# Delta rule: the norms and turns of queries, keys and values placed among the projection's panels, and the queries' norm factor placed in the output norm

### Which function is being tuned?

```
qkv = silu(causal_dwconv(concat([q, k, v]), gdn_conv_w))        # 3 x 1024 channels, 4 taps
q = l2_normalize(q.reshape(B, S, 8, 128)) * 128 ** -0.5         # x * rsqrt(sum(x * x) + EPS)
k = l2_normalize(k.reshape(B, S, 8, 128))
beta = sigmoid(b_a)
g = -exp(gdn_a_log) * softplus(a_a + gdn_dt_bias)
o_a = gdn_chunked(q, k, v, g, beta)                             # linear in q
o_a = rms_norm(o_a, gdn_norm_w) * silu(z_a)                     # x * rsqrt(mean(x * x) + EPS) * w
```

### Which lines change?

The two narrow panels are multiplied first, and the key panels ahead of those of the queries. Behind each panel its squares are taken by ScalarE, and three panels later summed by one matmul whose 8 columns put the sum into one row of a bank. The keys' inverse norm is made by Ln and Exp on 8 rows, split into three bfloat16 rows, spread by one matmul for each head and multiplied in; then keys and values are turned, behind the panels too. The queries are not multiplied by their norm: their sums are turned to tokens, and `QEPS` = 128 EPS (sum + EPS) takes EPS's place in the root of the output norm, now one activation for each 128 tokens.

```diff
-    columns("gdn_qkv", w_in2, G_Q, 4, 6)
     narrow("gdn_b", w_in2, G_B, 8)
     narrow("gdn_a", w_in2, G_A, 8)
+    def gdn_block(p):
+        return p + 8 if p < 8 else p - 8 if p < 16 else p
+    seg("gdn_qkv", 4, 6, lambda i, j: w_in2[:, :, bass.ds(G_Q + gdn_block(4 * i + j) * P, P)], [8] * 4, P, list(range(4)))
...
+    G_TURNS = [(e, p) for p in range(15, 27) for e in (p - 15, p - 11) if (e < 8 if e == p - 15 else 8 <= e < 16)]
...
+    def gdn_token_dve(dve, st):
+        dve.wait_ge(small_pe, 1)
+        dve.tensor_copy(gs[:, 0:2, :, :].rearrange("p a b c -> p (a b c)"), ps[6][:, 0:64]).then_inc(l2_tok, 1)
+        dve.wait_ge(l2_tok, 1)
+        st.done(dve.tensor_scalar(NGC, GC, -1.0, None, ALU.mult))
+        st.done(dve.tensor_scalar(QEPS, ps[6][:, 64:96].rearrange("p (c h) -> p c h", c=QB), EPS, 128 * EPS, ALU.add, ALU.mult))
+        dve.wait_ge(small_act, 2)
+        st.done(dve.tensor_tensor(BEGC, EGC, BETA, ALU.mult))
+
+    def gdn_token_act(act):
+        act.wait_ge(l2_tok, 1)
+        act.activation(EGC, GC, ACT.Exp).then_inc(small_act, 2)
+
+    def l2_square_act(act, p):
+        if p < 16:
+            if p >= 3:
+                act.wait_ge(l2_mm, p - 2)
+            act.wait_ge(conv_kept, p + 1)
+            act.activation(l2_squares[p % 3], qkv[:, gdn_block(p), :], ACT.Square).then_inc(l2_sq, 1)
+
+    def l2_sum_pe(pe, p):
+
+        row = p % 8
+        pe.wait_ge(l2_sq, p + 1)
+        pe.matmul(ps[6 + p // 8][0:8, :], l2_pick[:, 7 - row:15 - row], l2_squares[p % 3], start=row == 0, stop=row == 7).then_inc(l2_mm, 1)
+
+    def k_inverse_act(act):
+        act.wait_ge(l2_mm, 8)
+        act.activation(k_inverse, ps[6][0:8, :], ACT.Ln, bias=stat[0:8, 95:96]).then_inc(l2_log, 1)
+        act.wait_ge(l2_log, 1)
+        act.activation(k_inverse, k_inverse, ACT.Exp, scale=-0.5).then_inc(l2_inv, 1)
...
+            mm.then_inc(w_used, 1)
+            gdn_behind_pe(pe, p)
+        for p in range(24, 27):
+            gdn_behind_pe(pe, p)
+
+    def gdn_behind_pe(pe, p):
+        if 3 <= p < 19:
+            l2_sum_pe(pe, p - 3)
+        if 13 <= p < 21:
+            e = p - 13
+            if e == 0:
+                pe.wait_ge(row_ready, 1)
+            else:
+                pe.wait_ge(k_normed, e)
+            broadcast_row(pe, ps[6][:, :], row_k, 8, e, SEQ, True, True).then_inc(k_spread, 1)
+        for n, (e, at_panel) in enumerate(G_TURNS):
+            if at_panel == p:
+                if e < 8:
+                    pe.wait_ge(k_normed, e + 1)
+                else:
+                    pe.wait_ge(conv_kept, 8 + e + 1)
+                turn_block_pe(pe, g_turn_in[n], n, 0)
+        if p == 22:
+            small_gdn_pe(pe)
+
+    def gdn_behind_act(act, p):
+        if p == 2:
+            decay_act(act, 0, g_tmp, V_GA, beta_r)
+        for n, (e, at_panel) in enumerate(G_TURNS):
+            if at_panel == p - 1:
+                turn_block_act(act, g_turn_out[n], n, 0)
+        if p == 11:
+            k_inverse_act(act)
+        if p == 19:
+            act.wait_ge(l2_mm, 16)
+            act.activation(q_sums, ps[7][0:8, :], ACT.Copy).then_inc(l2_kept, 1)
+
+    def gdn_behind_dve(dve, st, p):
+        if p == 3:
+            decay_out_dve(dve, st, 0, gc_r, g_tmp, None)
+            dve.sem_inc(small_dve, 1)
+        if p == 5:
+            st.done(split_rows(dve, st, gc_r, row_g, 1.0, row_rest, row_half))
+        if p == 7:
+            dve.wait_ge(row_d, 2)
+            st.done(split_rows(dve, st, beta_r, row_b, 1.0, row_rest, row_half))
+        if p == 11:
+            dve.wait_ge(l2_inv, 1)
+            split_rows(dve, st, k_inverse, row_k, 1.0, row_rest, row_half).then_inc(row_ready, 1)
+        if 13 <= p < 21:
+            k = qkv[:, 8 + p - 13, :]
+            dve.wait_ge(k_spread, p - 12)
+            dve.tensor_tensor(k, k, ps[6][:, :], ALU.mult).then_inc(k_normed, 1)
...
-                x = act.activation(stat[:, 40 + 4 * (n % 2):44 + 4 * (n % 2)], B[0][:, 0:QB], ACT.Sqrt, bias=stat[:, 95:96], scale=1.0 / 128)
+                for c in range(QB):
+                    o = 40 + 4 * (n % 2) + c
+                    x = act.activation(stat[:, o:o + 1], B[0][:, c:c + 1], ACT.Sqrt, bias=QEPS[:, c, n:n + 1], scale=1.0 / 128)
...
-            multiply(pe, "gdn_qkv", u_of(u_hi), u_of(u_lo), ready=split_rows_pe(pe, 4), after=lambda: norm_sum_pe(pe, 4))
-            for name in ("gdn_b", "gdn_a"):
-                multiply(pe, name, u_of(u_hi), u_of(u_lo))
-            small_gdn_pe(pe)
-            pe.wait_ge(conv_kept, 24)
-            squares_pe(pe, l2_blocks, (0, range(16)), l2_sq, l2_mm)
-            block_norms_pe(pe, l2_blocks, l2_inv, l2_bc, l2_done)
-            pe.wait_ge(l2_done, 16)
-            turn_pe(pe, g_turn_in, 0)
+            multiply(pe, "gdn_b", u_of(u_hi), u_of(u_lo), ready=split_rows_pe(pe, 4), after=lambda: norm_sum_pe(pe, 4))
+            multiply(pe, "gdn_a", u_of(u_hi), u_of(u_lo))
+            gdn_project_pe(pe)
             pe.wait_ge(tok2_done, 16)
             gdn_pe(pe)
```

More of the change, by code:

```diff
@@ L1227, in build @@
     post2, _ = fixed("post2", [P, DK, SEQ], F32, UHI)
[L1229 to L1232, removed]
+    ssd_row, _ = fixed("ssd_row", [P, SEQ], BF16, PAIR_A)
+    ssd_rest, _ = fixed("ssd_rest", [16, SEQ], F32, PAIR_A + SEQ * 4)
+    ssd_half, _ = fixed("ssd_half", [16, SEQ], BF16, PAIR_A + SEQ * 8)
     conv_tap, conv_done, conv_kept = sem("conv_tap"), sem("conv_done"), sem("conv_kept")
-    l2_mm, l2_sq, l2_rt, l2_inv, l2_bc, l2_done = (sem("l2_" + n) for n in ("sum", "square", "root", "inverse", "spread", "done"))
+    l2_mm, l2_sq, l2_log, l2_inv, l2_tok, l2_kept = (sem("l2_" + n) for n in ("sum", "square", "log", "inverse", "token", "kept"))
+    row_ready, k_spread, k_normed = sem("k_row_ready"), sem("k_spread"), sem("k_normed")
     tok2_mm, tok2_done = sem("tok2_mm"), sem("tok2_done")
@@ L1246, in build, with conv_act @@
     small_pe, small_act, small_dve = sem("small_pe"), sem("small_act"), sem("small_dve")
-    def conv_act(act, name, dst, base, taps, wcol, bcol=None, q=None):
+    def conv_act(act, name, dst, base, taps, wcol, bcol=None, then=None, kept=None, block=lambda n: n):
         s = segs[name]
@@ L1256, in silu @@
             act.wait_ge(conv_done, base + n + 1)
-            act.activation(dst[:, n, :], conv_t[:, n % 2, :], ACT.Silu).then_inc(conv_kept, 1)
+            act.activation(dst[:, block(n), :], conv_t[:, n % 2, :], ACT.Silu).then_inc(conv_kept, 1)
+            if kept:
+                kept(n)
         for i, g in sums(act, name):
@@ L1262, in conv_act @@
                 upper_parts(act, name, i, j)
-                if n == 0 and q is not None:
-                    norm_root_act(act, q)
+                if then:
+                    then(n)
                 act.wait_ge(bank_read, read)
@@ L1267, in conv_act @@
                     act.wait_ge(conv_kept, base + n - 1)
-                act.activation(conv_t[:, n % 2, :], conv_in[:, n % 2, 4 - taps:4 - taps + SEQ], ACT.Identity, scale=v(wcol + n * taps),
+                act.activation(conv_t[:, n % 2, :], conv_in[:, n % 2, 4 - taps:4 - taps + SEQ], ACT.Identity, scale=v(wcol + block(n) * taps),
                                bias=0.0 if bcol is None else v(bcol + n)).then_inc(conv_tap, 1)
@@ L1272, in conv_act, with conv_dve @@
         silu(s.per * s.iters - 1)
-    def conv_dve(dve, name, base, taps, wcol):
+    def conv_dve(dve, name, base, taps, wcol, then=None, block=lambda n: n):
         s = segs[name]
@@ L1285, in conv_dve @@
                     x = conv_in[:, n % 2, 4 - taps + k:4 - taps + k + SEQ]
-                    dve.scalar_tensor_tensor(out=t, in0=x, scalar=v(wcol + n * taps + k), in1=t, op0=ALU.mult, op1=ALU.add).then_inc(conv_done if k == taps - 1 else conv_sum, 1)
+                    dve.scalar_tensor_tensor(out=t, in0=x, scalar=v(wcol + block(n) * taps + k), in1=t, op0=ALU.mult, op1=ALU.add).then_inc(conv_done if k == taps - 1 else conv_sum, 1)
                     if k < taps - 1:
                         dve.wait_ge(conv_sum, (base + n) * (taps - 2) + k)
+                if then:
+                    then(n)
     def small_keep_dve(dve, name, dst, rows):
@@ L1308, in decay_dve, with decay_in_dve, decay_out_dve @@
     def decay_dve(dve, st, n, x, y, bias, keep_dt):
+        decay_in_dve(dve, st, x, y, bias)
+        decay_out_dve(dve, st, n, x, y, keep_dt)
+    def decay_in_dve(dve, st, x, y, bias):
+        st.done(dve.tensor_scalar(x, x, v(bias, 1, slice(0, x.shape[0])), None, ALU.add))
+        dve.scalar_tensor_tensor(out=y, in0=x, scalar=-1.0, in1=x, op0=ALU.mult, op1=ALU.max).then_inc(row_d, 1)
+    def decay_out_dve(dve, st, n, x, y, keep_dt):
         rows = x.shape[0]
-        st.done(dve.tensor_scalar(x, x, v(bias, 1, slice(0, rows)), None, ALU.add))
-        dve.scalar_tensor_tensor(out=y, in0=x, scalar=-1.0, in1=x, op0=ALU.mult, op1=ALU.max).then_inc(row_d, 1)
         dve.wait_ge(row_a, 3 * n + 3)
@@ L1323, in build @@
```

(59 more changed lines are left out.)

### Where does the old version spend its time?

How to read it: one execution, slowest core, us unless ns; L and a number is a source line. 1 busy time by engine, 2 the same in 40 slices (tenths; PEclk the granted TensorE clock), 3 DMA queues, 4 the chain that set the end, 5 groups by cost and what they waited for, 6 DMA issues and landing times.

```text
span 2583.6 us, 32030 instructions
## 1 busy us (share of the span) xinstructions
PE 2462.9 (95%) x12976; PEld 1948.6 (75%) x12976; DVE 1344.5 (52%) x2035; ACT 879.4 (34%) x1453; POOL 120.3 (5%) x156
## 2 busy tenths in 40 slices
PE   7999999997999999999999997888898899999997
PEld 6888888885566668888888886777776687788886
DVE  5444334436557447544433772433374763777723
ACT  4222223321344445322222433334246243433321
POOL 0000000000022210000000000222200000000000
PEclk9999999897999999999999996898898999999998
DMA  5333334330212125333333331000031132233331
GB/s 165 98 98 94 98 97 115 95 82 1 61 58 66 46 98 163 88 94 96 95 104 94 90 83 33 2 2 2 10 91 33 52 96 82 79 95 96 100 97 48
DMA packets 372466, 200.05 MB, mean 77 GB/s; under 512 B 12000, under 2 KB 364512, under 8 KB 372320
## 3 DMA queue, kind: packets, MB, share of 16 engines
q1 hardware_dynamic: 372320, 198.01, 26.5%
HBM read 190.38 MB, written 7.60 MB: 77 GB/s over the span
## 4 chain that ended last, share of the span: by engine, by line
PE 90%; DVE 6%; ACT 3%; issue 1%; DMA 0%; POOL 0%; DVEq 0%; SPq 0%; ACTq 0%
PE ps L510 21%; PE ps L511 21%; PE ps L512 21%; PE ps L370 2%; PE ps L1005 2%; PE ps L758 2%; PE ps L372 2%; PE ps L371 2%; PE ps L1041 2%; PE ps L777 1%; PE ps L2006 1%; PE ps L2008 1%; PE ps L2007 1%; PE ps L892 1%; PE ps L1500 1%; PE ps L1495 1%
## 5 line engine op out<-in xcount | busy, mean ns | idle before, releaser
L510 PE MATMUL ps<-u_hi,w_hi 128*128 128x512 f32 x1608 | 632.1, 393 | 3.0 <-DVE w_lo L443 2.1
L511 PE MATMUL ps<-u_lo,w_hi 128*128 128x512 f32 x1608 | 629.5, 391 | 0.0
L512 PE MATMUL ps<-u_hi,w_lo 128*128 128x512 f32 x1608 | 629.4, 391 | 0.0
L443 DVE TENSOR_TENSOR w_lo<-w_raw,w_hi 128x1024 fp32r<-128x1024 f32 (+2 forms) x366 | 423.0, 1156 | 306.7 <-ACT w_hi L459 305.6
L459 ACT ACTIVATE w_hi<-w_raw 128x1024 fp32r<-128x1024 f32 (+2 forms) x366 | 366.1, 1002 | 461.3 <-PE ps L512 432.6
L510 PEld LDWEIGHTS ps<-u_hi,w_hi 128*128 128x128 f32 x1608 | 300.1, 187 | 72.4 <-DVE w_lo L443 3.0
L511 PEld LDWEIGHTS ps<-u_lo,w_hi 128*128 128x128 f32 x1608 | 300.3, 187 | 67.8 <-issue 2.1
L512 PEld LDWEIGHTS ps<-u_hi,w_lo 128*128 128x128 f32 x1608 | 300.2, 187 | 67.8 <-issue 1.4
L512 PE MATMUL ps<-mid_hi,w_lo 128*128 128x512 f32 x528 | 208.6, 395 | 0.0
L510 PE MATMUL ps<-mid_hi,w_hi 128*128 128x512 f32 x528 | 208.6, 395 | 0.0
L511 PE MATMUL ps<-mid_lo,w_hi 128*128 128x512 f32 x528 | 208.5, 395 | 0.0
(11 more groups left out here) (411 smaller groups left out, 3424.3 us busy)
## 6 DMA issues: line engine op xcount, KB each, us to landing
w_raw<-w_in_dram SPq DMA_DIRECT2D x101, 512.0 KB, 3.8
w_raw<-ffn_w_gate_dram SPq DMA_DIRECT2D x44, 512.0 KB, 3.9
w_raw<-ffn_w_up_dram SPq DMA_DIRECT2D x44, 512.0 KB, 3.8
w_raw<-w_up_dram SPq DMA_DIRECT2D x44, 512.0 KB, 3.7
w_raw<-ffn_w_down_dram SPq DMA_DIRECT2D x32, 512.0 KB, 3.7
w_raw<-w_out_dram SPq DMA_DIRECT2D x24, 512.0 KB, 3.6
w_raw<-w_down_dram SPq DMA_DIRECT2D x16, 512.0 KB, 3.6
w_raw<-ffn_w_down_dram SPq DMA_DIRECT2D x16, 384.0 KB, 3.3
```

What stands on the lines that cost most here:

```text
L443: dve.tensor_tensor(lo, raw, hi.bitcast(F32), ALU.subtract).then_inc(w_split, 1)
L510: pe.matmul(out, wh, h_k, start=k0 + k == 0, stop=False)
L511: pe.matmul(out, wh, l_k, start=False, stop=False)
L512: mm = pe.matmul(out, wl, h_k, start=False, stop=end)
```

### What were the times without the change?

| What | Value |
|---|---|
| median of 3 runs | 2586.06 us (2581.49 to 2586.92) |
| profiled execution, its time and span | 2585.37 us, 2583.6 us |
| TensorE matmul busy | 2462.9 us (95%) |
| vector engine busy | 1344.5 us (52%) |
| ScalarE busy | 879.4 us (34%) |
| GpSimd busy | 120.3 us (5%) |
| mean granted clock of TensorE | 0.963 of full speed |

### Faster or slower?

Faster: a run takes 1.4% less time than it did.

The changed kernel takes 2547.43 us in the median of four runs (2546.49 to 2552.17), against 2583.77 us for the kernel before (2581.32 to 2586.92, four runs): a ratio of 0.9862, 95% interval 0.9844 to 0.9881, or 36 us saved. The profiled execution has a span of 2545.9 us and a mean granted clock of 0.971.

The account below looks back on a forecast made before the run. TensorE was taken to bound the kernel during the wide panels. The terms 71.8 - 29 - 9.7 + 1.3 - 4 gave 30 us saved, perhaps 2 more from overlap: 2554 us predicted, range 2542 to 2567.

Parts of the forecast that it names:

- The removed stage, 71.8 us: Delta-rule preparation from the last narrow product to the heads' first matmul: 71.8 us, all on the chain, removed.
- What TensorE pays among the panels, 29 us: Behind the panels, TensorE pays 29 us in its own time for sums, turns, key spreads and small turns.
- The sums: Behind the panels: 16 sums of squares at 0.86 us, the kernel's other float32 sum's price, 13.8 us.
- The turns: Behind the panels: 16 turns at 0.68 us each, 10.9 us of TensorE's time.
- The eight key spreads: Behind the panels: eight key spreads at no more than 0.39 us each, 3.1 us of TensorE's time.
- The new tail, 9.7 us: After the last wide panel: SiLU's end at 4.9 us, last copies with turns about 3, Exp with table about 1.8.
- Slower heads, 4 us less 1.3 for a table load: In the heads: four single roots for one cost 4 us over four pairs; a 1.28 us table load goes.
- The sum, 30 to 32 us: Whole kernel: 30 us saved, with perhaps 2 more from spreads and roots that overlap.
- The way to a slower kernel, TensorE standing 2.5 us at each sum: Between panels: TensorE waits 2.5 us at each of 16 sums, 40 us more, 2594 us; slower given 0.04.

### Why was the prediction right, and what it did not see?

The forecast was 2554 us, 2542 to 2567, and faster; 2547.43 us was measured, 36 us faster.

**The main cause** is that the serial stage ahead of the heads (71.8 us on the chain from the last projection product to their first matmul) was made of other operations in a better order; where the norms and turns run matters little. With all of the new norms and turns put behind the last panel again, one after the other, the kernel still took 2548.58 us. The largest part, 14.1 us, is the sums of squares, and what was won there is mostly clock. The old form, 64 matmuls that show as 128 products of 128 weight columns by 2 moving columns, took 27.45 us at a granted clock of 0.50. With TensorE kept busy ahead of them the first 32 took 3.56 us at 1.00, and then the clock fell; at that pace all would take 14.2 us (an estimate, four times 3.56). The new form took 13.6 us behind the last panel, 4.8 of them at 0.52 before the clock rose to 1.00, so some 11.3 at the full clock (an estimate, 8.8 and 0.52 times 4.8); among the panels, at 1.00, it took 15.3 us (16 at 0.96). So at the same clock the two forms lie within some 3 us of each other, and most of the 14.1 us is the clock, which the old form lost and the new one regained.

By the stretch from the input norm's sum to the first matmul of the heads, 208.7 us before and 173.5 after:

| Part, and the run that isolates it | us of the stretch |
|---|---|
| sums: 16 matmuls of 8 by 512 columns for 64 of 128 by 2, mostly by the clock (with the norms behind the last panel, the old form put back alone: 191.2 for 177.1) | 14.1 |
| queries neither spread nor multiplied (this alone in the kernel before: 200.2) | 8.5 |
| narrow panels first, decay rows behind the wide ones (alone: 201.6) | 7.1 |
| norms and turns behind the panels (put behind the last one: 177.1 for 173.5) | 3.6 |
| the rest: key spreads as bfloat16 rows, turns inside other waits (not isolated) | 1.9 |

The last row is what the four runs leave of 35.2. The parts are not strictly additive: two were taken from the kernel before, two from the changed one.

**The removed stage, 71.8 us.** Right: it stood on the chain as a whole, and all of it went.

**What TensorE pays among the panels, 29 us.** Right within 10%, in part by luck: the time from the norm's sum to the last panel rose by 26.6 us, from 136.9 to 163.5, but errors in its terms offset each other. The sums were taken at 0.86 and measured 0.95 to 0.96, 15.3 us for 13.8. The turns were taken at 0.68 and measured 0.44 behind the panels, since 0.68 was the length of one in a chain that waits for each copy; and only 12 of the 16 lie ahead of the last panel's end, the last four being counted again in the tail: 5.3 us for 10.9. The eight key spreads took 2.4 us for 3.1. Not priced were 2.2 us of panel products: the first one straight behind a sum took 0.43 us in place of 0.23.

**The new tail, 9.7 us.** Right: 1593.9 to 1603.9, 10.0 us, made of the steps named: convolution, SiLU, the last turns and copies, one table load of 1.28.

**Slower heads, 4 us less 1.3 for a table load.** Wrong in size: the heads were not 2.7 us slower, they take 220.5 us in place of 223.2. Four roots take 0.73 us in place of 0.27, which is 0.46 for each pair of heads and not 1. In the kernel before with the queries' part alone, which has the four roots as well, the heads take 222.7 us; so neither size nor sign of the roots' cost can be told from the spread between kernels (220.3 to 224.2 us in six variants).

**The sum, 30 to 32 us.** The stretch to the heads, 33.1 by the forecast's terms (71.8 less 29 and 9.7), gave 35.2, since the 29 was 2.4 too high and the tail 0.3 too low. The heads gave 2.7 in place of costing 2.7. A further 2.8 lie behind the heads, some 2 of them in the next projection's start, at 0.63 us a matmul before and 0.40 now; the forecast had no term for these. Ahead of the stretch 2.95 were lost, where nothing was changed. That makes the 37.7 us between the two profiled spans; the medians differ by 36.

**The way to a slower kernel, TensorE standing 2.5 us at each sum.** It did not happen: between the first wide panel and the last TensorE was busy 157.90 of 157.90 us, with the vector engine at 113.2 and ScalarE at 82.4.

**What the prediction did not see** is that its sum compares two forms as much as two places. It priced the new sums at 13.8 us and left the old ones inside the 71.8, without saying that they stood there at 27.5, nor that they ran at half clock. A reader could have taken "behind the panels" for the reason. TensorE is the bound among the panels, so its own work is paid in full there; only the other engines' waits are hidden, and by the run with everything behind the last panel that was worth 3.6 us of the stretch, and nothing that could be told in the whole time.

### What carries over to other kernels?

Work moved behind an engine that is already full is not hidden from that engine: price it at that engine's own time, and count as gain only the waits on other engines. Before a reordering, look at the operations in the stage and at the granted clock beside them. Here matmuls that load 128 columns of weights for 2 moving columns ran at half clock; turned round, with the data as the moving side and 8 columns, one of them ones, as the weights, the same sums let it rise to 1.00, and 14.1 us were saved. A factor that a later norm divides out needs no pass over the data; here that was worth 8.5 us.

### What did the runs show of the hardware?

TensorE lost its granted clock while its records showed it busy without a break. In the kernel before with filler matmuls ahead of the sums, the clock was 1.00 (2.4 GHz) ahead of the 128 products of 2 columns and over the first 32 of them (3.56 us), 0.71 over their first 11.7 us and 0.50 (1.2 GHz) over the rest, with matmuls and weight loads busy 11.70 of 11.70 us in the first part. Behind the last panel, after 5.3 us of waiting in both cases, the same products stayed at 0.50, while with the sums of 512 columns the clock rose, 0.63 over the first 6.3 us and 1.00 after. So a busy row does not mean a full clock; the row with the granted clock has to be read beside it. The Trainium skill (TensorE: Matmul & The Clock Gate, Part 1) says that "activity releases the throttle"; here the clock fell with the records busy throughout, so a busy record is no measure of that activity, and the measurement decides.

A weight load of 8 columns took 87 ns, and one of 128 columns 188 ns in the projections and 140 ns in the turns, all at the full clock; in the old sums at half clock it took 333 ns. The Trainium skill (the same page, Part 2, the step on LDWEIGHTS) says that a load's time scales with its column count and not with its rows. The trace agrees in direction: 16 times the columns took up to 2.2 times as long, not 16. On rows it agrees: in the small turns a load of 8 rows by 128 columns took 136 ns, beside the 140 of the turns with 128 rows.

A turn (four transposes of 128 by 128) took 0.44 us among the panels and 0.67 in a chain where each waits for a copy: here the length read from a chain with waits was half as much again as the price in a dense stream. A price read from another form was too low: the input norm's sum, with 128 weight columns, took 0.86 us, and a sum of squares with 8 took 0.96 among the panels, with 0.20 more in the product straight behind it.
